# A LayerNorm-and-modulate stage under a matmul stream: the shift moved from ScalarE to VectorE, the variance product one product earlier

## The edit

In the first LayerNorm, `shifted` on VectorE now computes scale-and-shift into `sq` with one `tensor_scalar` instruction per piece, and ScalarE computes the same scale-and-shift a second time, straight from `x1` into the high part `yhi`; before, ScalarE wrote `sq` and then copied it to `yhi`. `low` subtracts as before. The `residual` of each tile follows its `high` at once, where before all 24 stood in the "in" visits. The normalizing of a band now lies wholly in visits 3 to 6 of the next band, where before its last two tiles spilled into the band after that. The variance product of the first LayerNorm stands one visit earlier (after the third visit), and so does that of the second (after the seventh), with `rstd` moved alike. For the last band, `spread` stands one bank-emptying earlier in VectorE's order.

```diff
@@ -2581,21 +2581,21 @@
                     visit(n)
                     if n >= KD and n % KD == 0:
                         mean(n // KD - 1, n // KD - 1)
-                    if n >= KD and n % KD == 3:
+                    if n >= KD and n % KD == 2:
                         variance(n // KD - 1)
                 first = NB * KD
                 for n in range(first, len(VISITS) - NB * KD):
                     visit(n)
                     if n == first:
                         mean(2, 2)
-                    if n == first + 3:
+                    if n == first + 2:
                         variance(2)
                 for n in range(len(VISITS) - NB * KD, len(VISITS)):
                     visit(n)
                     kind, i, m, b, u = VISITS[n]
                     if b and m == 1:
                         mean(NB + b - 1, b - 1)
-                    if b and m == 7:
+                    if b and m == 6:
                         variance(NB + b - 1)
                 mean(2 * NB - 1, NB - 1)
                 variance(2 * NB - 1)
@@ -2694,21 +2694,18 @@
                     act.wait_ge(sd_s, q + 1)
                     act.activation(sd, sd, ACT.Exp, scale=-0.5).then_inc(rs_done, 1)
 
-                def high(b, ks):
-
-                    for k in ks:
-                        act.wait_ge(xh_done, KD * b + k + 1)
-                        for c, c0, c1 in parts(b):
-                            ins = act.activation(sq[:, k, c0 - b * BW:c1 - b * BW], x1[:, k, c0:c1], ACT.Identity,
-                                                 scale=gmod[:, k, c:c + 1], bias=bmod[:, k, c:c + 1])
-                        ins.then_inc(t_done, 1)
-                    for k in ks:
-                        act.wait_ge(t_done, KD * b + k + 1)
-                        act.activation(yhi[:, k, band_cols(b)], sq[:, k, :], ACT.Copy).then_inc(h_hi, 1)
+                def high(b, k):
+
+                    act.wait_ge(xh_done, KD * b + k + 1)
+                    for c, c0, c1 in parts(b):
+                        ins = act.activation(yhi[:, k, c0:c1], x1[:, k, c0:c1], ACT.Identity,
+                                             scale=gmod[:, k, c:c + 1], bias=bmod[:, k, c:c + 1])
+                    ins.then_inc(h_hi, 1)
 
                 def residual(b, k):
 
                     act.wait_ge(t_done, KD * b + k + 1)
+                    act.wait_ge(h_hi, KD * b + k + 1)
                     xk = x1[:, k, band_cols(b)]
                     act.activation(xk, xk, ACT.Identity, scale=ga[:, k:k + 1], bias=ba[:, k:k + 1]).then_inc(xa_done, 1)
 
@@ -2735,27 +2732,24 @@
                 for n in range(NB * KD):
                     mix(n)
                     b, x = divmod(n, KD)
-                    if b == 2 and x == 0:
-                        high(0, (6, 7))
                     if b and x == 0:
                         square(b - 1, b - 1)
-                    if b and x == 3:
+                    if b and x == 2:
                         rstd(b - 1)
-                    if b and x >= 5:
-                        high(b - 1, (2 * x - 10, 2 * x - 9))
+                    if b and 3 <= x < 7:
+                        for k in range(2 * x - 6, 2 * x - 4):
+                            high(b - 1, k)
+                            residual(b - 1, k)
                 first = NB * KD
                 for n in range(first, AT["out", 0, 0, 0]):
                     evac_in(n)
                     if n == first:
-                        high(1, (6, 7))
                         square(2, 2)
-                    if n == first + 3:
+                    if n == first + 2:
                         rstd(2)
                         for k in range(KD):
-                            high(2, (k,))
-                    if first + 5 <= n < first + 5 + NB:
-                        for k in range(KD):
-                            residual(n - first - 5, k)
+                            high(2, k)
+                            residual(2, k)
                 for n in range(AT["out", 0, 0, 0], len(VISITS)):
                     kind, i, x, b, u = VISITS[n]
                     if kind == "in":
@@ -2768,7 +2762,7 @@
                                 final(0, k)
                         if x == 1:
                             square(NB + b - 1, b - 1)
-                        if x == 7:
+                        if x == 6:
                             rstd(NB + b - 1)
                 square(2 * NB - 1, NB - 1)
                 for k in range(KD):
@@ -2892,11 +2886,31 @@
                     xk = x1[:, k, band_cols(b)]
                     dve.tensor_tensor(xk, xk, sd, ALU.mult).then_inc(xh_done, 1)
 
+                def shifted(b, k):
+
+                    dve.wait_ge(qs_done, b + 1)
+                    dve.wait_ge(xh_done, KD * b + k + 1)
+                    for c, c0, c1 in parts(b):
+                        ins = dve.tensor_scalar(sq[:, k, c0 - b * BW:c1 - b * BW], x1[:, k, c0:c1], gmod[:, k, c:c + 1],
+                                                bmod[:, k, c:c + 1], ALU.mult, ALU.add)
+                    ins.then_inc(t_done, 1)
+
                 def low(b, k):
 
                     dve.wait_ge(h_hi, KD * b + k + 1)
+                    dve.wait_ge(t_done, KD * b + k + 1)
                     dve.tensor_tensor(ylo[:, k, band_cols(b)], sq[:, k, :], yhi[:, k, band_cols(b)].bitcast(F32),
                                       ALU.subtract).then_inc(lo_done, 1)
+
+                def split_h(b, ks):
+
+                    for k in ks:
+                        scaled(b, b, k)
+                        shifted(b, k)
+                        if k:
+                            low(b, k - 1)
+                    if ks[-1] == KD - 1:
+                        low(b, KD - 1)
 
                 def evac_in(n):
                     kind, i, j, b, u = VISITS[n]
@@ -2928,34 +2942,20 @@
                     if n + 1 < KD:
                         add_grid(n + 1)
                     combine(n)
-                    if b == 2 and x == 0:
-                        low(0, 6)
-                        low(0, 7)
                     if b and x == 0:
                         centre(b - 1, b - 1)
                     if b and x == 1:
                         spread(b - 1)
-                    if b and x >= 4:
-                        scaled(b - 1, b - 1, 2 * x - 8)
-                        scaled(b - 1, b - 1, 2 * x - 7)
-                    if b and x >= 5:
-                        low(b - 1, 2 * x - 10)
-                        low(b - 1, 2 * x - 9)
+                    if b and 3 <= x < 7:
+                        split_h(b - 1, range(2 * x - 6, 2 * x - 4))
                 first = NB * KD
-                low(1, 6)
-                low(1, 7)
                 centre(2, 2)
                 evac_in(first)
+                spread(2)
                 evac_in(first + 1)
-                spread(2)
                 evac_in(first + 2)
-                evac_in(first + 3)
-                for k in range(KD):
-                    scaled(2, 2, k)
-                    if k:
-                        low(2, k - 1)
-                low(2, KD - 1)
-                for n in range(first + 4, len(VISITS)):
+                split_h(2, range(KD))
+                for n in range(first + 3, len(VISITS)):
                     kind, i, x, b, u = VISITS[n]
                     if kind == "in":
                         evac_in(n)
```

## The program it belongs to

```python
def layer_norm(x, g, b, eps=1e-5):
    mu = jnp.mean(xf, axis=-1, keepdims=True)
    var = jnp.mean(jnp.square(xf - mu), axis=-1, keepdims=True)
    return (xf - mu) * lax.rsqrt(var + eps) * g + b

def trunk_layer(x, mod, lw, init):
    shift1, scale1, gate1, shift2, scale2, gate2 = jnp.split(mod[:, None, :], 6, axis=-1)
    mix, finals = mixer(x * (1 + scale1) + shift1, lw, init)
    x = layer_norm(ALPHA * x + gate1 * mix, lw["ln1_g"], lw["ln1_b"])
    hid = jnp.square(jax.nn.relu((x * (1 + scale2) + shift2) @ lw["w_mlp_in"]))
    x = layer_norm(ALPHA * x + gate2 * (hid @ lw["w_mlp_out"]), lw["ln2_g"], lw["ln2_b"])
    return x, finals
```

## The kernel as it stood

| | before |
|---|---|
| median of 3 runs | 3169.27 us (3168.76 to 3171.76) |
| profiled execution, its own time | 3171.76 us |
| its span in the profile | 3170.0 us |
| granted TensorE clock, mean over the span | 0.963 |
| PE busy | 2955.1 us (93%) |
| PEld busy | 2857.7 us (90%) |
| DVE busy | 1679.8 us (53%) |
| ACT busy | 1150.5 us (36%) |
| POOL busy | 742.3 us (23%) |

### Its profile

How to read it: one execution, slowest core, us unless ns; L and a number is a source line. 1 busy time by engine, 2 the same in 40 slices (tenths; PEclk the granted TensorE clock), 3 DMA queues, 4 the chain that set the end, 5 groups by cost and what they waited for, 6 DMA issues and landing times. The chain is left out here.

```text
span 3170.0 us, 42641 instructions
## 1 busy us (share of the span) xinstructions
PE 2955.1 (93%) x17520; PEld 2857.7 (90%) x17520; DVE 1679.8 (53%) x2269; ACT 1150.5 (36%) x1740; POOL 742.3 (23%) x363
## 2 busy tenths in 40 slices
PE   6999995999999869799997989999999999999996
PEld 6999995988889759799997889999989999999995
DVE  6677664143444466799996630455763322223237
ACT  2677775333453331144443310101472122111224
POOL 0211211110011012354450423343312121121120
PEclk9999997999999879899998999999999999999998
DMA  6123221100101033544443442422311111111111
GB/s 232 57 93 114 92 83 50 35 19 29 49 26 37 17 94 109 182 119 116 117 120 102 165 149 73 152 102 100 116 40 47 40 41 47 41 41 47 41 41 66
DMA packets 110879, 256.83 MB, mean 81 GB/s; under 512 B 20784, under 2 KB 54576, under 8 KB 110576
## 3 DMA queue, kind: packets, MB, share of 16 engines
q1 hardware_dynamic: 100912, 214.28, 20.7%
q10 hardware_dynamic: 9792, 40.11, 3.4%
HBM read 197.96 MB, written 56.37 MB: 80 GB/s over the span
## 5 line engine op out<-in xcount | busy, mean ns | idle before, releaser
L2550 PE MATMUL bank<-yhi,mrg_hi 128*128 128x384 f32 x1560 | 525.3, 337 | 3.2 <-POOL mrg_lo L2493 1.8
L2550 PE MATMUL bank<-yhi,mrg_lo 128*128 128x384 f32 x1560 | 521.9, 335 | 0.0
L2550 PE MATMUL bank<-ylo,mrg_hi 128*128 128x384 f32 x1560 | 521.9, 335 | 0.0
L2493 POOL TENSOR_TENSOR mrg_lo<-mrg_raw,mrg_hi 128x1024 fp32r<-128x1024 f32 x69 | 169.9, 2463 | 696.5 <-ACT mrg_hi L2648 696.5
L2517 PE MATMUL bank<-yhi,mrg_hi 128*128 128x384 f32 x864 | 292.5, 339 | 30.7 <-POOL mrg_lo L167 20.7
L2550 PEld LDWEIGHTS bank<-yhi,mrg_hi 128*128 128x128 f32 x1560 | 293.5, 188 | 6.7 <-POOL mrg_lo L2493 2.8
L2550 PEld LDWEIGHTS bank<-ylo,mrg_hi 128*128 128x128 f32 x1560 | 293.5, 188 | 1.2 <-issue 0.3
L2550 PEld LDWEIGHTS bank<-yhi,mrg_lo 128*128 128x128 f32 x1560 | 293.4, 188 | 0.0
L2517 PE MATMUL bank<-ylo,mrg_hi 128*128 128x384 f32 x864 | 290.9, 337 | 0.0
L2517 PE MATMUL bank<-yhi,mrg_lo 128*128 128x384 f32 x864 | 290.8, 337 | 0.0
L1755 PE MATMUL bank<-hhi,s_hi 128*128 128x384 f32 x768 | 265.0, 345 | 23.6 <-POOL s_lo L180 20.4
(11 more groups left out here) (396 smaller groups left out, 6425.5 us busy)
## 6 DMA issues: line engine op xcount, KB each, us to landing
mrg_raw<-in_mlp_units SPq DMA_DIRECT2D x64, 512.0 KB, 3.5
ada<-in_w_ada SPq DMA_DIRECT2D x32, 512.0 KB, 3.6
s_raw<-in_s_units SPq DMA_DIRECT2D x32, 512.0 KB, 4.5
mid_gates<-gate ACTq DMA_DIRECT2D x24, 576.0 KB, 3.1
gt<-mid_gates SPq DMA_DIRECT2D x24, 576.0 KB, 3.7
gla_raw<-in_gla_units SPq DMA_DIRECT2D x25, 512.0 KB, 3.7
lru_raw<-in_lru_units SPq DMA_DIRECT2D x24, 512.0 KB, 6.8
x<-in_x_t SPq DMA_DIRECT2D x16, 576.0 KB, 9.0
```

Of the source, the lines that this page charges most:

```text
L2493: pool.tensor_tensor(WLO[SLOT[u]], S.raw[u % 2], WHI[SLOT[u]].bitcast(F32), ALU.subtract).then_inc(S.split_done, 1)
L2550: mm = pe.matmul(out, wt[SLOT[u]][:, w], r[:, k, band_cols(b)], start=(k == first and y == 0), stop=(k == last and y == 2))
```

## A guess before measuring

TensorE, stopping only where its order meets an operand not ready, was taken to bound these stages; 4.2 + 1 - 1.1 + 2 - 1.4 + 3 = +7.7 us gave 3177 us, range 3170.5 to 3182.5 us.

## Measured

The kernel now needs 0.56% more time.

| | before | after |
|---|---|---|
| median | 3170.52 us (3168.70 to 3174.04, 6 runs) | 3188.19 us (3182.76 to 3196.92, 6 runs) |
| ratio after / before | | 1.0056, 95% interval 1.0038 to 1.0074 |
| profiled execution, its own time / span | 3171.76 / 3170.0 us | 3195.43 / 3193.7 us |
| PE busy | 2955.1 us | 2961.1 us |
| DVE busy | 1679.8 us | 1695.5 us |

The change made the kernel slower by 17.7 us; 7.7 us were forecast. The single executions of the changed kernel spread over 14 us, and the profiled one is a long one, so that its spans show more than the medians do. The last two rows of the table measure within one profile each, and so leave out what differs ahead of the touched stages: over all the profiles here the first mean product starts between 2250.4 and 2259.3 us. The stretch with the first LayerNorm grew by 850.6 - 832.4 = 18.2 us, the second LayerNorm and the tail by 3.6 us.

What follows compares the result with a forecast made beforehand.

Steps and rivals of the forecast that it cites:

- where the earlier variance product stops: First LayerNorm: TensorE's waits at the variance product change by +4.2 us (band 0), +1 us (band 1), -1.1 us (last band).
- the small gain: First LayerNorm: TensorE's wait for a weight split goes, as residuals no longer stand ahead of it, -1.4 us.
- the second LayerNorm: Visits of 2.1 us there: one inner variance product costs 2.1 us more, the last about 1 us, +3 us.
- what counts is not the work taken off ScalarE but where the variance product stands: First LayerNorm: TensorE reaches each variance product 4.17 us sooner, its sums sooner only where something ahead of them goes.
- the slow start behind a stop: First LayerNorm: TensorE starts slow after the new long wait of band 0, estimated at +2 us.

## Looking back

### Why the prediction was wrong

The direction was right and the size was not: 17.7 us slower, where 7.7 us had been forecast. The main cause of the slowdown is that TensorE, which works in a fixed order and bounds this part, was made to stop for longer at the products that feed the LayerNorm. In the profile its stops around the first LayerNorm went from 8.0 to 20.2 us, and some 30 more matmuls behind them ran at 1.2 GHz. Two parts of the change do this, each by itself. The earlier variance product alone, put into the kernel before, costs 22.0 us (ratio 1.0069, 1.0055 to 1.0083). The new split alone (the scale-and-shift on VectorE, and the split of a band with its residuals packed into four visits) costs 10.7 us (1.0037, 1.0024 to 1.0050). Together they cost 17.7 us, mainly since the new split, late as it is, takes away work that the earlier variance product would wait for: with the earlier variance product alone the two later variance waits are 7.90 and 5.25 us, with the whole change 4.25 and 0 us.

- **Right for two of three: where the earlier variance product stops.** The prediction said that TensorE would reach it 4.17 us sooner with the sums no earlier, so that the wait of the first band grows from 0.6 to about 4.8 us, that of the second by 1 us from 3.8 us, and that the last band's 1.1 us goes. With the whole change the waits were 4.73, 4.25 and 0 us. Put alone into the kernel before, the earlier variance product had waits of 4.73, 7.90 and 5.25 us. The reason given for the second and third, that the low parts of the last two tiles no longer stand ahead of the sums, is borne out: with the residuals moved back the second band's mean product waited for 0.74 us only, and the variance wait was 3.88 us. The third came out as forecast, but not for the reason given alone, as TensorE also stopped for 6.46 us at the mean product just ahead of it and was slow behind that stop.
- **Right: the small gain.** The wait for a weight split (1.4 us) went, as forecast, since the residuals no longer stand ahead of it; with the residuals moved back it was 2.5 us. The waits for the low parts, forecast to stay, went from 1.1 to 0.5 us.
- **Close in size, partly by luck: the second LayerNorm.** From the weight wait ahead of it to the end the kernel took 3.6 us more, where 3 us were forecast. The forecast had read 3.0 us of waits at both inner variance products; in the trace only one of them waited, for 1.34 us, and its weight load's wait was counted beside it. The stops grew by 1.5 us only, and slow matmuls behind a stop of 3.42 us gave about 1.9 us. With the earlier variance product alone the same stops were there without the slow matmuls, and this part grew by 1.0 us.
- **Wrong: the step that failed, "what counts is not the work taken off ScalarE but where the variance product stands".** It took for granted that the work on a band, now packed into four visits, still fits under them. It does not. VectorE and ScalarE wait for each other in a ring, and such a split visit takes 5.78 us where TensorE needs 4.17 us. The sum for the next mean comes late, and the two mean products, which had waited for nothing, wait for 4.28 and 6.46 us. These 10.7 us have no term in the sum. The ring was shown by changing its members: with the 24 residual instructions moved out of these visits a split visit took 4.98 us and the waits for the mean were 0.74 and 3.16 us; with the scale-and-shift moved from VectorE to ScalarE it took 6.87 us, the waits were 8.93 and 10.56 us, and the kernel took 3205.22 us (3168.40 us before). So ScalarE's share, two residuals of 0.71 us in each visit, had become part of the path, although ScalarE is busy for 36% of the whole span only.
- **Mis-sized: the slow start behind a stop.** One new stretch at half clock was in the sum, at 2 us. There were four such stretches, behind the stops of 4.73, 4.28, 4.25 and 6.46 us, where the kernel before had one, so three new ones instead of one, for about 6 us in all. In the second LayerNorm there was one more. The Trainium skill describes this in "TensorE: Matmul & The Clock Gate", section "What's actually happening": a gate passes only a part of the clock pulses, by how busy the array has been of late. The trace agrees: granted clock 1.00 up to the first stop and 0.50 for the 4 us behind it.
- **What stays open.** The profile of the earlier variance product alone shows 15.9 us of its 22.0 us. That VectorE's own work of 4.7 us per split visit is the rest of the lateness, once the residuals are gone, is read from the timeline (0.28 us idle in 4.98 us); no run spread that work over more visits. With the variance products and the residuals back at their old places the kernel still took 11.2 us more than before (ratio 1.0030, 1.0018 to 1.0041), of which the stretch in the profile shows 6.9 us. And whether moving the residuals back gains time in the full change was not resolved: 3186.12 us against 3188.19 us, with overlapping intervals.

### What to carry to other kernels

An engine at 53% or 36% of the span can still be late where it is used: when work is packed into fewer steps of the bounding engine, add up one whole step round the ring of engines that hand it on (here four instructions of 0.57 us, two high parts of 0.97 us, two residuals of 0.71 us and the gaps between them, 5.78 us) and compare it with the step it hides under (4.17 us). A product placed earlier in an in-order engine finishes sooner only if its operands do; if they don't, every step by which it is moved up is added to the wait. Do not add the prices of such parts up: a part that is late in one place can take work out of the way in another, and here 14.9 and 11.7 us alone made 18.2 us together. And read a wait from the timeline of the one engine: a count over a line can hold the same wait twice, for the matmul and for its weight load.

### What the runs showed of the hardware

- Around the first LayerNorm, stops of TensorE of 3.16 us (residuals moved back) to 10.56 us were followed by 4 to 13 matmuls at 1.2 GHz, and not by more of them the longer the stop was: 4 behind one of 7.98 us (the new split alone), 12 behind one of 4.73 us (the whole change). A stop of 3.42 us in the second LayerNorm was followed by them in the changed kernel and not with the early variance product alone, and in the kernel with the old variance place and the old residuals they also came, 12 of them, amid five stops of 0.2 to 0.7 us in a row. So a new stop can cost its own length and some 0.6 to 2 us beside it, at 0.32 instead of 0.17 us for each such matmul.
- VectorE's tensor-by-tensor instruction on 128x384 fp32 takes 0.56 us as a rule and 2.63 us where it starts during a weight split of GpSimd. After, VectorE's and then GpSimd's timeline:

```profile
2335.84 2.63 DVE L2887 TENSOR_TENSOR x<-x,yin 128x384 f32<-128x384 f32 x1
```

```profile
2335.65 2.40 POOL L2493 TENSOR_TENSOR mrg_lo<-mrg_raw,mrg_hi 128x1024 fp32r<-128x1024 f32 x1 [17.81 <-ACT mrg_hi L2648]
```

It ends 0.4 us behind GpSimd's (2338.47 and 2338.05), as if held until then. Two of the four split visits of the second band have this, each 7.4 us long (2334.65 to 2342.03) instead of 5.2 to 5.3 us, which fits the second mean product waiting for longer than the first (6.46 and 4.28 us). The copy that starts the next sum, with one SBUF input, was held in the same way once: 2.40 us instead of 0.36 us, at 2306.58 us, during GpSimd's instruction from 2306.15 to 2308.76 us; with the residuals moved back it was not, and from the second band's mean to its variance product passed 13.11 us instead of 15.13 us. The Trainium skill's "GPSIMD Engine Reference", section "Specifications", names the SBUF interface that the two engines share, with contention for VectorE instructions with two SBUF inputs; this instruction has two, and the trace agrees.
